# Output product by head groups, norms on its rows; token tile 0 ahead into the gathering; weight slots in row-pair memory

### What is the reference?

```python
# o_dil (384 wide), o_moba (384), o_mem (256): heads of the attention, per token
y = jnp.concatenate([rms_norm(merge_heads(o_dil), og_dil),
                     rms_norm(merge_heads(o_moba), og_moba),
                     rms_norm(merge_heads(o_mem), og_mem)], axis=-1) @ w_out
x = x + y
x = x + peer_ffn(rms_norm(x, g_ffn), w_peer_q, sub1, sub2, peer_u, peer_v)

# peer_ffn: 8 heads, each takes for every token 16 of 16384 experts
qry = h @ w_q                                  # 8 heads x 256
s1, s2 = scores of both halves of qry against 128 sub-keys each
top 16 of s1, top 16 of s2, top 16 of the 256 sums -> expert, gate (softmax)
a = sum_d h[d] * u[expert, d]                  # one row of u for each of 128 (head, place)
out = sum_e gelu(a_e) * gate_e * v[e]          # one row of v for each
```

### What does the change do?

The group norms are applied to the rows of the output product and no longer to `mixed_T`: each half row of a tile is made in three products, one for each head group, and VectorE adds each into `x`, times the group's factor. The gain goes into ScalarE's copy out of the attention, and the squares, before on GpSimd, are made there too. The block `mixed_out` is gone; its work is split by tiles and stands in the gathering's block. There tile 0 (tokens 0 to 127) goes ahead: product, norm, turn, the first head's queries and scores, and the first route, and then tile 1's, between the first gathers and the first addition. Three more weight slots of the attention, and `mixed_T` with its squares, lie in memory that later holds six of the nine pair buffers and the cross-attention's keys and values; three pair buffers are alone. Loads from `w_out` on are held back until the attention. The diff, cut to its core:

```diff
+SHARED_SLOTS, ALONE = 3, 3
...
-        if self.issued == len(self.sources) or not self.next:
+        if self.issued in (len(self.sources), self.until) or not self.next:
...
+    TAKEN = 2 if squares_out else 1
...
-                        pe.wait_ge(k.heads_taken.sem, k.heads_taken.at(i // 2 - 1))
+                        pe.wait_ge(k.heads_taken.sem, k.heads_taken.at(TAKEN * (i // 2 - 1)))
...
+                if squares_out:
+                    keep_busy(k, 0, 12)
...
-                    beside(pool, h)
...
-                        nc.scalar.activation(pairs_out(i + n if wide else i // 2), src,
-                                             ACT.Copy).then_inc(k.heads_taken.up(), 1)
+                        nc.scalar.activation(pairs_out(i + n if wide else i // 2), src, ACT.Copy,
+                                             scale=gain(i // 2) if gain else 1.0).then_inc(k.heads_taken.up(), 1)
+                        if squares_out:
+                            nc.scalar.activation(squares_out(i // 2), src, ACT.Square).then_inc(k.heads_taken.up(), 1)
...
+        k.stream.until = tiles["w_out"]
         first_projections(k, x, tiles, q_T, k_T, vs, masks, biases, groups)
-        mixed = sb("mixed_T", [P, DC, S], ctx=c)
-        squares = sb("mixed_squares_T", [P, DC, S], ctx=c)
+        k.stream.until = None
+        shared = sb("weights_then_pairs", [P, SHARED_SLOTS + 1, SLOT], ctx=outer, side="right")
+        k.stream.more_slots(shared[:, 0:SHARED_SLOTS, :])
+        mixed, squares = (shared[:, SHARED_SLOTS, n * DC * S:(n + 1) * DC * S].rearrange("p (c t) -> p c t", c=DC)
+                          for n in range(2))
...
-        def squared(pool, h):
...
-def mixed_out(k, x, mixed, squares, groups, group_norm, first, hT):
...
+        attention(k, heads, lambda p: mixed[:, p, :], lambda p: squares[:, p, :], lambda p: k.col("og_dil", p))
+        k.stream.fewer_slots()
+    return shared, mixed, squares
+
+class MixedOutput:
+
+    GROUPS = ((0, 1, 2), (3, 4, 5), (6, 7))
+    BANKS = ((0, 1, 2, 3, 6, 7), (0, 1, 2, 3, 0, 1))
+    PER_TILE = 6
+
+    def __init__(self, k, c, x, mixed, squares, groups, hT, junk, first):
+        self.k, self.x, self.mixed, self.squares, self.hT, self.junk, self.first = k, x, mixed, squares, hT, junk, first
+        self.of_group = groups[:, :].rearrange("p (c g) -> p c g", g=3)
+        self.group_f = k.sb("mixed_group_factors", [P, NT, 3], ctx=c)
+        self.f = k.sb("x_factors", [P, NT, 2], ctx=c)
+        self.diag = k.sb("x_diagonals", [P, NT, P], ctx=c)
+
+    def place(self, n):
+        tt, i = divmod(n, self.PER_TILE)
+        return tt, i // 2, i % 2, self.BANKS[tt][i]
+
+    def half_of(self, tt, j):
+        return self.x[:, tt, j * 512:(j + 1) * 512]
+
+    def group_sums(self, pe, tt):
+        k = self.k
+        for ch in range(DC):
+            last = mm(k, k.ps[:, 4 + tt, 0:3], self.squares[:, ch, tt * P:(tt + 1) * P], self.of_group[:, ch, :],
+                      ch == 0, ch == DC - 1)
+        last.then_inc(k.mixed_sums.up(), 1)
+
+    def projected(self, pe, n):
+        k = self.k
+        tt, g, j, bank = self.place(n)
+        if n < 2:
+            k.stream.wait_landed(pe, self.first + j)
+        elif n >= self.PER_TILE:
+            i = n - self.PER_TILE
+            pe.wait_ge(k.mixed_added.sem, k.mixed_added.at(i + 1 if i < 4 else n - 4 + 1))
+        w = k.stream.view(self.first + j, DC, 512)
+        for ch in self.GROUPS[g]:
+            last = mm(k, k.ps[:, bank, :], self.mixed[:, ch, tt * P:(tt + 1) * P], w[:, ch, :],
+                      ch == self.GROUPS[g][0], ch == self.GROUPS[g][-1])
+        last.then_inc(k.mixed_products.up(), 1)
+
+    def turned(self, pe, tt):
+        k = self.k
+        pe.wait_ge(k.diags_ready.sem, k.diags_ready.at(tt + 1))
+        if tt == 0:
+            pe.wait_ge(k.mixed_shifted.sem, k.mixed_shifted.at(2))
+        else:
+            pe.wait_ge(k.mixed_added.sem, k.mixed_added.at(self.PER_TILE + 4))
+        for j in range(2):
+            for n in range(4):
+                ch = 4 * j + n
+                last = mm(k, k.ps[:, (4, 2)[tt] + j, n * P:(n + 1) * P], self.x[:, tt, ch * P:(ch + 1) * P],
+                          self.diag[:, tt, :])
+            last.then_inc(k.mixed_turned.up(), 1)
+
+    def group_shift(self, dve, tt):
+        k = self.k
+        dve.wait_ge(k.mixed_sums.sem, k.mixed_sums.at(tt + 1))
+        k.nc.vector.tensor_scalar(self.group_f[:, tt, :], k.ps[:, 4 + tt, 0:3], 1e-6, None,
+                                  ALU.add).then_inc(k.mixed_shifted.up(), 1)
+
+    def group_inverse(self, dve, tt):
+        k = self.k
+        dve.wait_ge(k.mixed_rooted.sem, k.mixed_rooted.at(tt + 1))
+        k.v(k.nc.vector.reciprocal(self.group_f[:, tt, :], self.group_f[:, tt, :]))
+
+    def added(self, dve, n):
+        k = self.k
+        tt, g, j, bank = self.place(n)
+        dve.wait_ge(k.mixed_products.sem, k.mixed_products.at(n + 1))
+        if g:
+            dve.wait_ge(k.mixed_added.sem, k.mixed_added.at(n - 1))
+        k.nc.vector.scalar_tensor_tensor(out=self.half_of(tt, j), in0=k.ps[:, bank, :], scalar=self.group_f[:, tt, g:g + 1],
+                                         in1=self.half_of(tt, j), op0=ALU.mult, op1=ALU.add
+                                         ).then_inc(k.mixed_added.up(), 1)
+
+    def scaled(self, dve, tt):
+        k, v, f = self.k, self.k.nc.vector, self.f[:, tt, :]
+        dve.wait_ge(k.row_sums.sem, k.row_sums.at(2 * (tt + 1)))
+        k.v(v.tensor_tensor(f[:, 0:1], f[:, 0:1], f[:, 1:2], ALU.add))
+        v.tensor_scalar(f[:, 0:1], f[:, 0:1], 1.0 / D, 1e-6, ALU.mult, ALU.add).then_inc(k.mixed_shifted.up(), 1)
+        dve.wait_ge(k.mixed_rooted.sem, k.mixed_rooted.at(NT + tt + 1))
+        k.v(v.reciprocal(f[:, 0:1], f[:, 0:1]))
+        v.tensor_scalar(self.diag[:, tt, :], k.ident, f[:, 0:1], None, ALU.mult).then_inc(k.diags_ready.up(), 1)
+
+    def taken(self, dve, tt, j):
+        k = self.k
+        dve.wait_ge(k.mixed_turned.sem, k.mixed_turned.at(2 * tt + j + 1))
+        gains = k.cols("g_ffn")[:, 4 * j:4 * j + 4].unsqueeze(2).to_broadcast([P, 4, P])
+        k.nc.vector.tensor_tensor(self.hT[:, 4 * j:4 * j + 4, tt * P:(tt + 1) * P],
+                                  k.ps[:, (4, 2)[tt] + j, :].rearrange("p (c n) -> p c n", c=4), gains,
+                                  ALU.mult).then_inc(k.mixed_taken.up(), 1)
+
+    def group_root(self, act, tt):
+        k = self.k
+        act.wait_ge(k.mixed_shifted.sem, k.mixed_shifted.at(tt + 1))
+        k.nc.scalar.activation(self.group_f[:, tt, :], self.group_f[:, tt, :], ACT.Sqrt).then_inc(k.mixed_rooted.up(), 1)
+
+    def row_sums(self, act, tt):
+        k = self.k
+        for j in range(2):
+            act.wait_ge(k.mixed_added.sem, k.mixed_added.at(self.PER_TILE * tt + 4 + j + 1))
+            if tt:
+                act.wait_ge(k.row_sums.sem, k.row_sums.at(2 * tt + j - 1))
+            k.nc.scalar.activation(self.junk[:, j, :], self.half_of(tt, j), ACT.Square,
+                                   accum_out=self.f[:, tt, j:j + 1]).then_inc(k.row_sums.up(), 1)
+
+    def row_root(self, act, tt):
+        k = self.k
+        act.wait_ge(k.mixed_shifted.sem, k.mixed_shifted.at(NT + tt + 1))
+        k.nc.scalar.activation(self.f[:, tt, 0:1], self.f[:, tt, 0:1], ACT.Sqrt).then_inc(k.mixed_rooted.up(), 1)
...
-        self.rows = k.sb("row_pairs", [P, PAIR_BUFFERS, 2 * D], ctx=c)
+        alone = k.sb("row_pairs", [P, ALONE, 2 * D], ctx=c)
+        half = lambda n, i: shared[:, n, i * 2 * D:(i + 1) * 2 * D]
+        self.pairs = ([alone[:, b, :] for b in range(ALONE)] + [half(SHARED_SLOTS, 1), half(SHARED_SLOTS, 0)]
+                      + [half(n, i) for n in range(NT) for i in range(2)])
...
+        elif j == ALONE:
+            pool.wait_ge(k.mixed_sums.sem, k.mixed_sums.at(NT))
+        elif j == ALONE + 1:
+            pool.wait_ge(k.mixed_products.sem, k.mixed_products.at(NT * MixedOutput.PER_TILE))
...
-        for h in range(PH):
+        for tt in range(NT):
+            for side in range(2):
+                def query(ps, kk, side=side, tt=tt):
+                    if kk % 4 == 0:
+                        nc.tensor.wait_ge(k.mixed_taken.sem, k.mixed_taken.at(2 * tt + kk // 4 + 1))
+                    return mm(k, ps[:, 0:P], k.stream.view(tiles["w_peer_q"], DC, 512)[:, kk, side * P:(side + 1) * P],
+                              hT[:, kk, tt * P:(tt + 1) * P], kk == 0, kk == DC - 1)
+                units.append((tiles["w_peer_q"], [lambda ps, kk=kk, query=query: query(ps, kk) for kk in range(DC)], "a",
+                              [copy_out(k, qT[:, 0, side, tt * P:(tt + 1) * P], P, P)]))
+            units.append((None, [lambda ps, side=side, tt=tt:
+                                 mm(k, ps[:, side * PK:(side + 1) * PK], qT[:, 0, side, tt * P:(tt + 1) * P], sub[:, side, 0, :])
+                                 for side in range(2)], "a",
```

(168 more changed lines are left out.)

35 lines of the change are left out of this document (17 added, 18 removed).

### What did one profiled run look like?

One profiled execution on the slowest core, in us unless ns is written; L12 is line 12 of the kernel. 1 busy time (PEld: TensorE's weight loads), 2 busy tenths in 40 slices (PEclk: granted clock), 3 DMA queues, 4 the chain that ended last, 5 costly groups with the idle time before them and its releaser, 6 DMA issues. The chain is left out here.

```text
span 2385.0 us, 34722 instructions
## 1 busy us (share of the span) xinstructions
PE 2072.7 (87%) x13924; PEld 1229.5 (52%) x13924; DVE 1016.4 (43%) x2291; ACT 614.5 (26%) x1547; POOL 428.1 (18%) x450
## 2 busy tenths in 40 slices
PE   7997767777877867999999999988899899999997
PEld 6854323333233212797875554444678765554444
DVE  4554766666556643456461111111386631111112
ACT  4332443434333432423420000000154310000000
POOL 3032443443334431020010000000030110000000
PEclk9998987888878967999999999999999999999999
DMA  7216999999999998522459999999635579999996
GB/s 236 82 52 235 420 418 418 419 419 418 415 418 417 409 421 316 193 73 90 174 217 427 426 427 428 426 428 426 228 132 214 182 305 427 427 427 428 426 427 257
DMA packets 129772, 782.80 MB, mean 328 GB/s; under 512 B 14132, under 2 KB 25015, under 8 KB 62647
## 3 DMA queue, kind: packets, MB, share of 16 engines
q1 hardware_dynamic: 89120, 502.40, 52.0%
q0 software_dynamic: 36864, 268.45, 27.2%
q10 hardware_dynamic: 3622, 9.65, 1.1%
HBM read 775.22 MB, written 5.24 MB: 327 GB/s over the span
## 5 line engine op out<-in xcount | busy, mean ns | idle before, releaser
L1593 PE MATMUL banks<-row_pairs,row_gates 64*64 64x512 f32 x2048 | 329.4, 739 | 192.1 <-ACT row_gates L1584 191.8
L1568 DVE SCALAR_TENSOR_TENSOR row_pairs<-row_pairs,h_rows 128x1024 f32<-128x1024 f32 x256 | 313.1, 1223 | 252.3 <-DMA row_pairs<-in_peer_rows,row_index 251.0
L1558 POOL DMA_INDIRECT row_pairs<-in_peer_rows,row_index x256 | 283.3, 1107 | 475.3 <-PE banks L1593 382.5
L493 PE MATMUL banks<-weight_ring,window_rows_T 128*64 128x256 f32 x2688 | 306.0, 382 | 31.2 <-DMA weight_ring<-in_moe_w_up 24.3
L3331 DVE COPY expert_hidden_T<-banks 128x256 f32<-128x256 f32 x64 | 27.2, 424 | 668.2 <-PE banks L3082 668.2
L1593 PEld LDWEIGHTS banks<-row_pairs,row_gates 64*64 64x64 f32 x2048 | 70.5, 150 | 411.4 <-issue 411.3
L493 PEld LDWEIGHTS banks<-weight_ring,window_rows_T 128*64 128x64 f32 x2688 | 199.6, 137 | 149.1 <-issue 36.5
L3297 ACT ACTIVATE expert_outputs<-banks 128x512 f32<-128x512 f32 x64 | 38.2, 597 | 618.7 <-PE banks L493 618.7
L3227 POOL COPY window_rows_T<-sorted_rows_T 128x512 f32 x62 | 38.2, 617 | 784.7 <-PE banks L493 767.7
L1576 ACT ACTIVATE row_dots_squashed<-row_dots 128x1 f32<-128x1 f32 x256 | 51.8, 202 | 385.7 <-DVE row_pairs L1568 385.1
L3098 PE MATMUL banks<-expert_outputs,gate_of_window_row 64*128 64x512 f32 x512 | 127.2, 615 | 1.9 <-ACT expert_outputs L3297 1.9
(11 more groups left out here) (482 smaller groups left out, 3079.8 us busy)
## 6 DMA issues: line engine op xcount, KB each, us to landing
weight_ring<-in_moe_w_gate SPq DMA_DIRECT2D x44, 2048.0 KB, 31.6
weight_ring<-in_moe_w_up SPq DMA_DIRECT2D x42, 2048.0 KB, 34.8
weight_ring<-in_moe_w_down SPq DMA_DIRECT2D x24, 2048.0 KB, 37.0
more_weight_slots<-in_moe_w_up SPq DMA_DIRECT2D x20, 2048.0 KB, 34.3
more_weight_slots<-in_moe_w_down SPq DMA_DIRECT2D x20, 2048.0 KB, 33.2
gain_bias_h_T<-in_moe_w_gate SPq DMA_DIRECT2D x20, 2048.0 KB, 34.7
sixth_weight_slot<-in_moe_w_down SPq DMA_DIRECT2D x20, 2048.0 KB, 34.8
weight_ring<-in_xa_wkv SPq DMA_DIRECT2D x8, 2048.0 KB, 28.5
```

The costliest lines, as they stand in the source:

```text
L493: return k.nc.tensor.matmul(out, lhsT, rhs, start=start, stop=stop)
L1558: pool.indirect_dma_start(self.rows[:, b, :], None, k.dram["peer_rows"], bass.IndirectOffsetOnAxis(ap=self.index[:, tt, slot:slot + 1], ax ...
L1568: k.nc.vector.scalar_tensor_tensor(u, u, 1.0, self.h[:, self.place(j)[0], :], ALU.mult, ALU.mult, accum_out=self.dots[:, b:b + 1]).then_in ...
L1593: last = k.nc.tensor.matmul(k.ps[places, 2 * tt + half, :], self.gate[tokens, b, :], self.rows[tokens, j % PAIR_BUFFERS, D + half * 512:D ...
```

### What were the times without the change?

| | before |
|---|---|
| median of 3 runs | 2383.93 us (2382.6 to 2389.54) |
| profiled execution, span | 2385.0 us |
| PE busy | 2072.7 us (87%) |
| DVE busy | 1016.4 us (43%) |
| ACT busy | 614.5 us (26%) |
| POOL busy | 428.1 us (18%) |
| bytes moved by DMA | 782.80 MB, mean 328 GB/s |
| of them, gathered rows (software queue) | 268.45 MB |

### What was predicted before the run?

The prediction took the transfer of the gathered row pairs to set the first block's end. An earlier start (23 us) plus a moved load (5) minus losses (3) gave 25 us, so 2358 us, range 2350 to 2369.

### What happened to the run time?

New time over old: 0.988, so faster.

The changed kernel takes 2357.24 us (median of 4 runs, 2356.78 to 2360.94) against 2384.88 us before (median of 4 runs); the ratio is 0.988, with a 95% interval of 0.9867 to 0.9893, so 25 to 32 us less. The profiled executions have spans of 2385.0 and 2355.1 us, 29.9 us apart.

What follows compares the result with a forecast made beforehand.

Steps and rivals of the forecast that it cites:

- The transfers bound the stretch: First block: transfer of the gathered row pairs sets its end, from a DMA share of 1.02 at 421 GB/s at 245 us.
- The first gather: After attention: only token tile 0 stands ahead of the first row-pair transfer, so it starts near 193 us, 23 us earlier.
- The prediction's own terms: From 150.51 us: product 13.7, sums 2, tile 1's products 5, turn 2, queries and scores 6, route 10, waits 2 to 3 us.
- The last query tile: This 2 MB weight load, before issued at 218.67 us beside the gathers, lands during attention: 5 us saved at 418 GB/s.
- The give-back: Losses taken off: 2 us for thin slack before TensorE's first row addition, 1 us for added squares and filler products behind attention.
- The sum: Whole forecast gain: 23 us from the earlier start, plus 5 us of moved load, minus 3 us lost, 25 us.
- The way to a slower kernel: Tile 1's chain holds first addition and second route until some 35 us after nine buffers fill: about 2394 us; slower, chance 0.03.

### Why was the prediction right?

The main cause of the 27.6 us (2384.88 to 2357.24 us) is that the gathers, 256 transfers of 1 MB at a full DMA share, begin 25.0 us earlier, at 191.66 in place of 216.64 us, because the first of them waits for token tile 0 alone and no norm stands before its output product; besides, 2.1 MB of weights have left their stretch, which is 4.6 us shorter (691.20 to 686.62 us). Both reach the end of the first block in full: the second block begins 29.7 us earlier.

- **The transfers bound the stretch.** The prediction read this from a DMA share of 1.02 beside TensorE and VectorE two thirds busy. With seven weight loads (14.7 MB) left out and all the computing kept, first to last gather fell by 37.8 us, to 648.82 us; with the start put back by 19.0 us, the last gather came 19.1 us later. By their bytes at 418 GB/s the loads left out would be 35 us.
- **The first gather, forecast near 193 us, 23 us earlier.** It came at 191.66 us. The prediction's own terms (product, sums, turn, queries, route, waits) add to 191.2 to 192.2 us, so it was the step from the terms to 193 that was about 1 us off; the terms hold: tile 0's product took 13.9 us for 13.7, queries and scores 5.5 for 6, the route 10.0 for 10, and only the group sums, 3.4 us for 2, were clearly longer. With the first route put behind tile 1's norm and turn, and the filler products of TensorE there removed, the first gather came at 207.21 us: the route's place is worth 15.6 us against that order. Some 1.5 us of them belong to the fillers, as without them the granted clock stood at 0.50 and the turn took 3.41 us in place of 1.95 us. The other 9.4 us are the rest of the change, the norms behind the product and the first queries for one tile in place of two; no run parts these two.
- **The last query tile, forecast at 5 us.** With one weight slot less in the attention, and this tile loaded beside the gathers again, the stretch took 691.77 us, 5.15 us more. Loads of SyncE and gathers of GpSimd therefore share the same transfer time, here 5.15 us for 2.1 MB. The Trainium skill, in "DMA: Bandwidth & Descriptors", section "Issuing engines are not separate DMA queues", says that transfers started by scalar, sync or gpsimd run on the same 16 DMA engines and interleave. This run agrees.
- **The give-back, forecast at 3 us: the term that was mis-sized.** The prediction put the first addition near 213 us and the second route's end near 230 us, found the slack thin, and took off 2 us, and 1 us more for the squares and fillers behind attention. Its nine buffers were to cover until about 217 us. The addition came at 208.64 us, the route ended at 223.8 us, and the DMA share stayed at 1.00 to 1.02 throughout, so the 2 us were not lost. Slack was there but small: with tile 1's chain held back by 40 more filler products on TensorE, the addition came 8.9 us later (217.55 us) and the transfers stood still for about 4.5 us, from 216.6 us on. So about 4.4 us of slack stood there, and even an addition at 213 us would have cost about nothing. Whether the 1 us was lost is not shown: the block behind attention begins at 151.68 in place of 150.51 us, but among the kernels with the same code up to there it begins between 151.43 and 153.15 us; what there is of it lies inside the 25.0 us.
- **The sum.** 23 + 5 - 3 = 25 us was forecast; by the profiles it is 25.0 + 4.6 = 29.6 us, by the medians 27.6 us with an interval of 25 to 32 us. The two small errors (2 us at the start, 2 us of give-back) went the same way. That the median lies within 1 us of the forecast 2358 us is partly luck: the medians show 2 us less than the profiled executions, and 25 us off the 2383.93 us that the prediction started from are 2359 us.
- **The way to a slower kernel,** a gap of more than 35 us behind the first nine buffers, did not come near: the change has no gap, and 8.9 us of added delay make one of 4.5 us.

### What carries over to other kernels?

Where a stretch runs at a full DMA share, its time is start plus bytes: find what its first transfer really waits for (here one tile's indices, not both tiles'), put the rest behind it, and move loads that are needed anyway into an earlier stretch in which the transfers idle. Work put behind the first transfers is free as long as the buffers that they fill last; a run with filler products at that place measures that slack, and the DMA share in stretches of 2 us shows where it ends. An engine's waits for buffers do not tell whether the transfers or the chain is the limit; leaving out bytes and keeping the work does.

### What did the runs show of the hardware?

- With gathers from GpSimd and loads from SyncE mixed, the changed kernel moves 417 GB/s on average from 194 to 880 us, and 412 to 420 GB/s in stretches of 40 to 110 us from 210 us on. The Trainium skill, in "DMA: Bandwidth & Descriptors", section "Bandwidth", has 425 GB/s measured for 16 MB on a single core, and about 358 GB/s when both cores of a pair stream. The trace agrees with the first; no run here has a second core busy.
- Seven loads of 2.1 MB cost more than their bytes at that rate: 37.8 us for 14.7 MB is 388 GB/s, against 407 GB/s for the one load (2.1 MB in 5.15 us). During attention, where such loads run without gathers, the changed kernel moves 380 to 395 GB/s at a DMA share of 1.04 to 1.05, against 420 GB/s at 1.01 where gathers run without such loads (800 to 880 us). So a full DMA share is not one rate: these loads moved fewer bytes in the same time. Why was not looked into.
- A slow start of TensorE's additions did not show in the gathers. With the first route behind tile 1 and the filler products kept, TensorE sat idle for 12.4 us before its first addition, the granted clock was 0.50 (the 1.2 GHz level) from 215 to 223 us, and the 16 records of the first two additions took 3.87 us; in the changed kernel it had idled 0.46 us, the clock was 1.00 (2.4 GHz), and they took 1.95 us. First to last gather is 686.73 and 686.62 us. Ahead of the first gather a lower clock did show: with the fillers removed as well, TensorE sat idle for 2.78 us, the clock was 0.50 from 193 to 196 us, and the turn of tile 1 took 3.41 us in place of 1.95 us.
